# Hybrid streaming encoder: latent attention that loads its probabilities, and differential attention with its steps in another order

## The chip, the cores and the metric

The kernel runs on one core of a Trainium2 chip. The metric is the device time of one execution in microseconds (us), lower is better. Engines are named as the profile names them: PE is TensorE (PEld its weight loads), DVE is VectorE, ACT is ScalarE, POOL is GpSimd, and SP issues DMAs.

## The reference, cut to what matters

Two layers work on a prompt of 512 rows with 16 meta rows ahead of it, and on 8 streams of 16 new rows. The change touches the prompt's part of the two attentions; each has 8 heads, and each query sees its own chunk of 64 positions and all before it.

```python
# latent attention (MLA), per head h
s = (q_nope @ k_nope.T + q_pe @ k_pe.T) * scale          # 96 columns in all
p = softmax(where(mask, s, -inf))                        # over the visible keys
o = p @ v                                                # v has 64 columns
# differential attention, per head h, two maps m = 0, 1
s_m = (q_m @ k_m.T) * scale + bias(t5_bucket)
pd = softmax(s_0) - lam * softmax(s_1)
o = pd @ v                                               # v has 128 columns, then rmsnorm
# after both
m = sigmoid(gate_a) * P_a(o_a) + sigmoid(gate_b) * P_b(o_b)
```

## The kernel before, in words

Each engine has its own program, and counting semaphores order them. All of it is float32; the large projections are made of three products of high and low parts, and PE reads the high part `w_hi` (made by ACT, L1171) and the low part `w_lo` (made by DVE, L1620, once `w_hi` is there), split from a loaded block `w_raw` by the helper `split`. A block lies in one of two slots.

Both prompt attentions go through the heads in pairs, in a loop over `i2`; `u` counts the pair's eight units, four to a head. A unit is one tile of 128 queries and its visible keys: 144, 272, 400 or 528 of them for i = u % 4 = 0 to 3. I write unit 0 to unit 3 for a head's four. `step_after(i2, u, n, final)` names the unit that is n units further.

**Latent attention, `mla_prompt`** (att["mla"]). A unit's steps are: PE `scores` (L617) into PSUM; DVE `maxima` (L1678, scale, mask and row maximum into `ms`, then the negated maximum, L1680); ACT `exps` (L1208, with the row sums); DVE `finish` (L1687 reciprocal of the sums, L1689 the whole row of `ms` times it); PE `turn` (L628 the 16 meta keys, L630 one transpose for every 128 keys); ACT `transposed` (L1214, L1215, copies to `mla_eT`); PE `values` (L642, L644): the values of 64 columns are the loaded operand and the 128 transposed probabilities of each key tile are moved, in two passes each, and the result is the transposed output, 64 rows by 128 queries; DVE `outputs` (L1696) copies it to `obT`. The order on PE in unit u is scores(u+2), values(u-1), turn(u); on ACT transposed(u), exps(u+2); on DVE finish(u+1), outputs(u-1), maxima(u+2). Ahead of the stage PE forms the absorbed queries `q_abs` (L832, L833), behind it comes the latent attention of the streams, whose PE part waits for all of `out_done`.

**Differential attention, `diff_prompt`** (att["diff"]). A unit's steps are: PE `scores` of both maps (L687); DVE `maxima` (L1738 twice, L1741); ACT `exps` (L1239 twice); DVE `finish` (L1748, L1751, and L1753, which combines the two maps); PE `turn` (L700, L702); ACT `transposed` (L1246, L1247); PE `values` (L712, L714) into `d_out`; ACT `outputs` (L1256, L1257), which frees `d_out` for the next unit's values. Between these steps PE works on two blocks a head of another projection, `mix_part`, into one accumulator `d_acc`: in units 0 and 1 gate_b's block (eight products of `hn`), in units 2 and 3 the block of `P_b` (four products of `ob`). ACT `gate_b` (L1265, a tanh) empties `d_acc` in unit 2 and DVE `gated_b` (L1762) after unit 3, and PE waits for them before it starts the next block. ACT splits `w_hi` in units 0 and 2, and DVE `w_lo` in units 1 and 3.

The order within unit u is: PE mix_part, turn(u), scores(u+2), mix_part, values(u). ACT exps(u+1), in unit 2 gate_b, transposed(u), outputs(u-1), in even units the split. DVE maxima(u+1), in odd units the split, in unit 4 gated_b, finish(u). At a head's first unit `maxima` also writes a corner of the mask by a memset.

Of the kernel before, what the change touches and what calls it, by code (L numbers as in the profile page):

```python
# [18 lines left out]
ACT = mybir.ActivationFunctionType  # L19
AX = mybir.AxisListType.X  # L20
ds = bass.ds
# [72 lines left out]
def build(nc, x_prompt, x_sample, cache_a_k, cache_a_v, cache_b_ckv, cache_b_krope, state_ffn_conv,  # L94
# [6 lines left out]
    with ctx:  # L101
# [105 lines left out]
        assert names["keyT"][0] >= names["tok_out"][1]  # L207

# [322 lines left out]
        def _(e):  # L531
# [71 lines left out]
            def mla_prompt(l):  # L603
# [29 lines left out]
                def values(i2, u):  # L633
                    hh, i = divmod(u, QT)
                    step = l * H * QT + i2 * 2 * QT + u
                    if i == 0:
                        e.wait_ge(a["vs"], l * H + i2 * 2 + hh + 1)
                    e.wait_ge(a["pT"], step + 1)
                    e.wait_ge(a["out_done"], step - 1 if u else step)
                    e.sem_inc(past_wait, 1)  # L640
                    out = tq[VB * hh:VB * (hh + 1), u % 2, 0:P]
                    mm(out, mla_vs[0:META, hh, 0, :], mla_eT[0:META, u % 2, 0, :], start=True, stop=False)  # L642
                    for k in range(i + 1):
                        last = mm(out, mla_vs[:, hh, 1 + k, :], mla_eT[:, u % 2, 1 + k, :], start=False, stop=(k == i))  # L644
                    last.then_inc(a["out"], 1)

                def two_heads(i2, final):
                    for u in range(2 * QT):
                        then = step_after(i2, u, 2, final)
                        if then and u:  # L650
                            scores(*then)
                        if u:
                            values(i2, u - 1)
# [4 lines left out]
                    values(i2, 2 * QT - 1)  # L658
# [3 lines left out]
                with e.Fori(0, H // 2 - 1) as i2:  # L662
                    two_heads(i2, False)
                two_heads(H // 2 - 1, True)
# [497 lines left out]
        def _(e):  # L1162
# [37 lines left out]
            def mla_prompt(l):  # L1200
                a = att["mla"]

                def exps(i2, u):
# [4 lines left out]
                    act(ms[:, u % 2, 0:n], ms[:, u % 2, 0:n], ACT.Exp, bias=negmax[:, c:c + 1], accum_out=sums[:, c:c + 1]).then_inc(a["exp"], 1)  # L1208
# [21 lines left out]
            def diff_prompt(l):  # L1230
# [381 lines left out]
        def _(e):  # L1612
# [54 lines left out]
            def mla_prompt(l):  # L1667
# [14 lines left out]
                def finish(i2, u):  # L1682
                    n = META + P * (u % QT + 1)
                    c = 2 * (u % 2)
                    e.wait_ge(a["exp"], l * H * QT + i2 * 2 * QT + u + 1)
# [3 lines left out]
                    ts(ms[:, u % 2, 0:n], ms[:, u % 2, 0:n], recips[:, c:c + 1], None, ALU.mult).then_inc(a["p"], 1)  # L1689

                def outputs(i2, u):
                    hh, i = divmod(u, QT)
                    e.wait_ge(a["out"], l * H * QT + i2 * 2 * QT + u + 1)
                    e.sem_inc(past_wait, 1)
                    rows = slice(VB * hh, VB * (hh + 1))
                    copy(one(obT[rows, ds(i2, 1), i * P:(i + 1) * P]), tq[rows, u % 2, 0:P]).then_inc(a["out_done"], 1)  # L1696

                def two_heads(i2, final):
                    for u in range(2 * QT):
                        then = step_after(i2, u, 1, final)  # L1700
                        if then:
                            finish(*then)
                        if u:
                            outputs(i2, u - 1)
# [4 lines left out]
                    outputs(i2, 2 * QT - 1)  # L1709
# [4 lines left out]
                finish(0, 0)  # L1714
                e.drain()
                with e.Fori(0, H // 2 - 1) as i2:
                    two_heads(i2, False)
                two_heads(H // 2 - 1, True)

            def diff_prompt(l):  # L1720
# [43 lines left out]
                def two_heads(i2, final):  # L1764
                    for u in range(2 * QT):
                        then = step_after(i2, u, 1, final)
                        if then:
                            maxima(*then)
# [4 lines left out]
                        finish(i2, u)  # L1773
                        e.drain()
                    gated_b(i2, 1)
# [575 lines left out]
```

## Time and profile before

| | us |
|---|---|
| three runs | 3051.51, 3055.38, 3055.81; median 3055.38 |
| the profiled execution, its own time | 3043.57 |
| its span, first to last instruction | 3042.0 |
| mean granted clock of PE in it | 0.939 of full |
| PE busy (share of the span) | 2723.2 (90%) |
| PEld, DVE, ACT, POOL busy | 2505.8, 1467.0, 941.2, 252.0 |

Busy time is a sum over stages that have different limits, so it does not tell what a stage waits for. The granted clock is the share of full speed that PE was given; 1.00 is 2.4 GHz and 0.50 is 1.2 GHz. A timeline row gives the start, the duration of one instruction or of a run of equal ones, and in square brackets how long the engine was idle before it and what ended that.

### The profile page before, as it was taken

Reading aid. Unit: us, or ns where it says so; the run is one execution under the profiler, and the core shown is the slowest. Engines: PE = TensorE matmul, PEld = TensorE weight load, DVE = VectorE, ACT = ScalarE, POOL = GpSimd, SP = SyncE. Lnnn points to the kernel's source line nnn. Section 1 sums busy time; section 2 is a strip of 40 time slices with the busy share of each in tenths; the row PEclk is TensorE's granted clock in tenths of the full one; section 3 lists DMA queues with packets and bytes.
Section 4 is the critical chain, followed back from the end, with each engine's and each line's share of the span. In section 5 each row is a group of like instructions: output and inputs, shape, how many; then the busy total and the mean of one; then the engine's idle time right before and its main releaser. Section 6 shows DMA issues by size and latency. Waiting matters only on the chain.

```text
span 3042.0 us, 53054 instructions
## 1 busy us (share of the span) xinstructions
PE 2723.2 (90%) x17464; PEld 2505.8 (82%) x17464; DVE 1467.0 (48%) x2602; ACT 941.2 (31%) x2032; POOL 252.0 (8%) x684
## 2 busy tenths in 40 slices
PE   5898989789889899999988889997997999999996
PEld 5875879667689899999978568885776988999996
DVE  5635221244444674655657342213445347646375
ACT  3324223345421331322233332233453113323122
POOL 3100100110000010100001011011000001001010
PEclk8979989889999999999989899998999999999998
DMA  4220114411122222222123002234111222222222
GB/s 124 52 60 0 51 44 124 149 44 42 39 62 63 67 69 73 73 69 74 58 65 70 27 8 64 68 116 134 42 39 42 76 63 66 69 73 73 69 69 75
DMA packets 376797, 201.32 MB, mean 66 GB/s; under 512 B 66438, under 2 KB 368636, under 8 KB 376658
## 3 DMA queue, kind: packets, MB, share of 16 engines
q1 hardware_dynamic: 346722, 178.99, 21.0%
q10 hardware_dynamic: 25344, 12.27, 1.3%
q0 software_dynamic: 4592, 8.35, 0.9%
q8 instruction: 71, 1.16, 0.2%
q14 instruction: 68, 0.56, 0.1%
HBM read 183.84 MB, written 17.88 MB: 66 GB/s over the span
## 4 chain that ended last, share of the span: by engine, by line
PE 77%; DVE 6%; issue 6%; ACT 4%; DVEq 3%; DMA 2%; ACTq 1%; SPq 0%; POOL 0%; POOLq 0%
PE ps L547 21%; PE ps L551 20%; PE ps L548 20%; PE ps L687 1%; PE ps L644 1%; PE ps L714 1%; DVE rstd L1638 1%; DMA k_past<-in_cache_a_k 1%; ACT w_hi L1171 1%; PE ps L586 1%; PE ps L589 1%; PE ps L617 1%; PE ps L712 1%; DVEq L1749 1%; PE tp L702 1%
## 5 line engine op out<-in xcount | busy, mean ns | idle before, releaser
L547 PE MATMUL ps<-hn_hi,w_hi 128*128 128x328 f32 x2848 | 893.0, 320 | 13.7 <-DVE ob_lo L1937 7.7
L548 PE MATMUL ps<-hn_lo,w_hi 128*128 128x328 f32 x2848 | 878.3, 314 | 0.0
L551 PE MATMUL ps<-hn_hi,w_lo 128*128 128x328 f32 x2848 | 662.8, 315 | 0.0
L1620 DVE TENSOR_TENSOR w_lo<-w_raw,w_hi 128x1024 fp32r<-128x1024 f32 x300 | 366.9, 1223 | 511.4 <-ACT w_hi L1171 505.6
L1171 ACT ACTIVATE w_hi<-w_raw 128x1024 fp32r<-128x1024 f32 x300 | 316.7, 1057 | 849.0 <-PE ps L551 627.6
L547 PEld LDWEIGHTS ps<-hn_hi,w_hi 128*128 128x128 f32 x2848 | 539.1, 189 | 34.7 <-issue 29.8
L548 PEld LDWEIGHTS ps<-hn_lo,w_hi 128*128 128x128 f32 x2848 | 539.7, 190 | 0.2
L551 PEld LDWEIGHTS ps<-hn_hi,w_lo 128*128 128x128 f32 x2848 | 485.8, 189 | 0.0
L547 PE MATMUL ps<-s_hi,w_hi 128*128 128x328 f32 x704 | 220.7, 320 | 18.5 <-DVE w_lo L1620 14.0
L548 PE MATMUL ps<-s_lo,w_hi 128*128 128x328 f32 x704 | 220.3, 318 | 0.0
L551 PE MATMUL ps<-s_hi,w_lo 128*128 128x328 f32 x704 | 166.9, 320 | 0.0
L2055 DVE TENSOR_TENSOR hT<-ps,hT 128x656 f32 (+1 forms) x64 | 53.8, 841 | 223.4 <-PE ps L551 223.4
L547 PEld LDWEIGHTS ps<-s_hi,w_hi 128*128 128x128 f32 x704 | 135.8, 193 | 20.7 <-issue 20.7
L548 PEld LDWEIGHTS ps<-s_lo,w_hi 128*128 128x128 f32 x704 | 136.0, 193 | 0.0
L1738 DVE CUSTOM_DVE_ANT_0 d_s<-ps,d_bias 128x144 f32<-128x144 f32 (+3 forms) x128 | 59.9, 505 | 137.2 <-PE ps L687 136.7
L551 PEld LDWEIGHTS ps<-s_hi,w_lo 128*128 128x128 f32 x704 | 122.8, 193 | 0.0
L2281 POOL COPY st_out<-up 128x2 f32 x88 | 39.5, 448 | 786.6 <-ACTq L1562 786.6
L547 PE MATMUL ps<-oa_hi,w_hi 128*128 128x328 f32 x256 | 80.1, 319 | 21.4 <-DVE oa_lo L2030 21.4
L1239 ACT ACTIVATE d_s<-d_s,small 128x144 f32<-128x144 f32 (+3 forms) x128 | 72.4, 566 | 70.0 <-DVE small L1741 69.7
L547 PE MATMUL ps<-m_hi,w_hi 128*128 128x328 f32 x256 | 80.9, 322 | 8.6 <-DVE m_lo L2042 8.6
L2087 DVE SCALAR_TENSOR_TENSOR conv<-up,par,conv 128x672 f32<-128x672 f32 x88 | 81.4, 925 | 14.0 <-issue 12.2
L2089 DVE SCALAR_TENSOR_TENSOR conv<-up,par,conv 128x672 f32<-128x672 f32 x88 | 80.9, 919 | 12.7 <-issue 10.9
(333 smaller groups left out, 4130.7 us busy)
## 6 DMA issues: line engine op xcount, KB each, us to landing
w_raw<-in_w_in SPq DMA_DIRECT2D x98, 512.0 KB
w_raw<-in_w_up SPq DMA_DIRECT2D x88, 512.0 KB
w_raw<-in_w_down SPq DMA_DIRECT2D x32, 512.0 KB
out<-tok_out ACTq DMA_DIRECT2D x32, 256.0 KB, 2.3
k_past<-in_cache_a_k SPq DMA_DIRECT2D x16, 512.0 KB, 5.0
v_past<-in_cache_a_v SPq DMA_DIRECT2D x16, 512.0 KB, 3.5
w_raw<-in_w_a_br SPq DMA_DIRECT2D x16, 512.0 KB
w_raw<-in_w_out SPq DMA_DIRECT2D x16, 512.0 KB
```

The costliest lines, as they stand in the source:

```text
L547: mm(dst[:, c, :], w_hi[:, slot, k, :], x_hi[:, k, cols], start=(k == 0), stop=False)
L548: mm(dst[:, c, :], w_hi[:, slot, k, :], x_lo[:, k, cols], start=False, stop=False)
L551: last = mm(dst[:, c, :], w_lo[:, slot, k, :], x_hi[:, k, cols], start=False, stop=(k == nk - 1))
L586: mm(acc[:, slot, c, 0:HALF], w_hi[:, slot, k, :], x_hi[:, k, cols], start=(k == 0), stop=False)
L1171: act(w_hi[:, slot], w_raw[:, slot], ACT.Copy).then_inc(hi_done[slot], 1)
L1239: last = act(ds_[:, u % 2, m, 0:n], ds_[:, u % 2, m, 0:n], ACT.Exp, bias=negmax[:, c:c + 1], accum_out=sums[:, c:c + 1])
L1620: tt(w_lo[:, slot], w_raw[:, slot], w_hi[:, slot].bitcast(F32), ALU.subtract).then_inc(w_split[slot], 1)
L1738: e.tensor_tensor_reduce(ds_[:, u % 2, m, 0:n], d_scores[:, at:at + n], d_bias[:, hh, PM - n:PM], DIFF_SCALE, -3.0e38, ALU.add, ALU.max, m ...
L2055: tt(h, accs(s), h, ALU.add).then_inc(acc_free[s], 1)
L2087: stt(c, up[:, x, ag, 1:1 + CW], par[:, ds(f + 2 * FT, 1)], c, ALU.mult, ALU.add)
L2089: stt(c, up[:, x, ag, 2:2 + CW], par[:, ds(f + 4 * FT, 1)], c, ALU.mult, ALU.add).then_inc(up_used[x] if ag == 0 else gconv_done, 1)
L2281: copy(sout[:, 0:2, ds(t + ag * FT, 1)].rearrange("p r o -> p (r o)"), up[:, x, ag, PM:PM + 2]).then_inc(st_saved[x], 1)
```

## The change

In latent attention the probabilities are no longer scaled. `finish` and its semaphore are gone: `turn` waits for the exponentials, and `outputs` on DVE takes the reciprocal and scales the output (128 queries by 64 columns) on its way from PSUM into the new `o_tok`. For this `values` swaps its operands: the transposed probabilities (128 columns) are loaded, and the 64 columns of values are moved. The output then has queries on the partitions, so it has to be transposed: `values` does it for a pair of heads at once, one 128 by 128 tile in each of units 6 and 7 of a pair and units 0 and 1 of the next (`pair_tile`), DVE copies that tile to `obT`, and behind the last pair PE transposes two more tiles and DVE copies them. The row sums get four columns instead of two. The first pair is taken out of the loop.

In differential attention ACT issues `gate_b` ahead of `exps(u+1)`, and DVE issues `finish(u)` first, then the split and `gated_b`, and `maxima(u+1)` last.

```diff
# PE, mla_prompt
                 def turn(i2, u):
-                    e.wait_ge(a["p"], step + 1)
+                    e.wait_ge(a["exp"], step + 1)
...
-                def values(i2, u):
+                def values(i2, u, first):
...
-                    out = tq[VB * hh:VB * (hh + 1), u % 2, 0:P]
-                    mm(out, mla_vs[0:META, hh, 0, :], mla_eT[0:META, u % 2, 0, :], start=True, stop=False)
+                    tile = pair_tile(u, first)
+                    if tile is not None:
+                        mm(tq[:, u % 2, P:2 * P], o_tok[:, tile, :], ident, is_transpose=True, start=True, stop=True)
+                    out = tq[:, u % 2, 0:VB]
+                    mm(out, mla_eT[0:META, u % 2, 0, :], mla_vs[0:META, hh, 0, :], start=True, stop=False)
                     for k in range(i + 1):
-                        last = mm(out, mla_vs[:, hh, 1 + k, :], mla_eT[:, u % 2, 1 + k, :], start=False, stop=(k == i))
+                        last = mm(out, mla_eT[:, u % 2, 1 + k, :], mla_vs[:, hh, 1 + k, :], start=False, stop=(k == i))
...
+                e.wait_ge(a["out_done"], (l + 1) * H * QT)
+                e.sem_inc(past_wait, 1)
+                for i in range(2, QT):
+                    last = mm(tq[:, 0, (i - 1) * P:i * P], o_tok[:, i, :], ident, is_transpose=True, start=True, stop=True)
+                last.then_inc(a["p"], 1)
# new helper
+        def pair_tile(u, first):
+            return u - 6 if u >= 6 else (u + 2 if u < 2 and not first else None)
# ACT, diff_prompt
                     for u in range(2 * QT):
+                        if u % 4 == 2:
+                            gate_b(i2, u // 4)
                         then = step_after(i2, u, 1, final)
                         if then:
                             exps(*then)
-                        if u % 4 == 2:
-                            gate_b(i2, u // 4)
# DVE, mla_prompt
-                def finish(i2, u):
...
-                    ts(ms[:, u % 2, 0:n], ms[:, u % 2, 0:n], recips[:, c:c + 1], None, ALU.mult).then_inc(a["p"], 1)
-
-                def outputs(i2, u):
+                def outputs(i2, u, first):
...
+                    e.wait_ge(a["exp"], step + 1)
                     e.sem_inc(past_wait, 1)
                     e.reciprocal(recips[:, c:c + 1], sums[:, c:c + 1])
                     e.drain()
+                    e.wait_ge(a["out"], step + 1)
+                    e.sem_inc(past_wait, 1)
+                    tile = pair_tile(u, first)
+                    if tile is not None:
+                        copy(one(obT[:, ds(i2 if u >= 6 else i2 - 1, 1), tile * P:(tile + 1) * P]), tq[:, u % 2, P:2 * P])
+                    ts(o_tok[:, i, VB * hh:VB * (hh + 1)], tq[:, u % 2, 0:VB], recips[:, c:c + 1], None, ALU.mult).then_inc(a["out_done"], 1)
...
+                e.wait_ge(a["p"], l + 1)
+                e.sem_inc(past_wait, 1)
+                copy(obT[:, H // 2 - 1, 2 * P:], tq[:, 0, P:3 * P])
# DVE, diff_prompt
                         then = step_after(i2, u, 1, final)
-                        if then:
-                            maxima(*then)
+                        finish(i2, u)
                         if u % 2:
                             split(l, B_MB + 1 + u // 2, i2 * 2)
                         if u == 4:
                             gated_b(i2, 0)
-                        finish(i2, u)
                         e.drain()
+                        if then:
+                            maxima(*then)
```

## Rows read from the trace of the kernel before

**Rows 1.** The page, the chain that ended last by engine.
```profile
PE 77%; DVE 6%; issue 6%; ACT 4%; DVEq 3%; DMA 2%; ACTq 1%; SPq 0%; POOL 0%; POOLq 0%
```

**Rows 2.** Windows, latent stage of both layers: us, busy time of each engine, PEclk (granted clock), DMA share, GB/s.
```profile
212.00:313.00 101.00, 86.18 (x416) 53.54 (x416) 47.61 (x194) 41.24 (x130) 8.95 (x22) 0.80 0.00 1
1712.00:1805.00 93.00, 78.00 (x411) 48.78 (x410) 46.53 (x187) 39.95 (x130) 7.38 (x18) 0.88 0.00 1
```

**Rows 3.** Waits of PE, differential stage, layer 0: total us, times, longest.
```profile
PE tp L700 <- DVE d_s L1753: 10.5, 8, 1.4
PE ps L547 <- issue: 9.1, 8, 1.1
```

**Rows 4.** Timeline of PE, one head there: start, us, instruction, idle before it.
```profile
729.23 0.47 PE L551 MATMUL ps<-hn_hi,w_lo 128*128 128x328 f32 x2
731.89 0.39 PE L547 MATMUL ps<-ob_hi,w_hi 128*128 128x328 f32 x1 [1.14 <-issue]
738.50 0.27 PE L700 MATMUL tp<-consts,d_s 128*16 128x128 f32 x1 [1.31 <-DVE d_s L1753]
740.89 0.48 PE L712 MATMUL ps<-v_meta,d_eT 16*128 x2
755.98 0.39 PE L547 MATMUL ps<-ob_hi,w_hi 128*128 128x328 f32 x1 [1.14 <-issue]
```

**Rows 5.** Timeline of ACT, then of DVE, the same head.
```profile
731.10 0.69 ACT L1265 ACTIVATE mixed_b<-ps 128x656 f32 x1
734.73 1.04 ACT L1171 ACTIVATE w_hi<-w_raw 128x1024 fp32r<-128x1024 f32 x1
736.38 0.18 ACT L1239 ACTIVATION_READ_ACCUMULATOR d_s<-d_s,small 128x1 f32 x1
739.33 0.27 ACT L1246 ACTIVATE d_eT<-tp 16x128 f32<-16x128 f32 x1 [2.77 <-PE tp L702]
740.48 0.19 ACT L1257 ACTIVATION_READ_ACCUMULATOR o_sq<-ps,small  x1
...
734.14 0.31 DVE L1738 CUSTOM_DVE_ANT_0 d_s<-ps,d_bias 128x144 f32<-128x144 f32 x1 [2.99 <-PE ps L687]
735.91 1.23 DVE L1620 TENSOR_TENSOR w_lo<-w_raw,w_hi 128x1024 fp32r<-128x1024 f32 x1 [0.98 <-ACT w_hi L1171]
```

**Rows 6.** Timeline of PE, latent stage, layer 0: heads' first transposes, one wait, four transposes.
```profile
216.91 0.37 PE L628 MATMUL tp<-consts,ms 128*16 128x128 f32 x1 [0.92 <-DVE ms L1689]
233.01 0.38 PE L628 MATMUL tp<-consts,ms 128*16 128x128 f32 x1
...
256.82 0.28 PE L628 MATMUL tp<-consts,ms 128*16 128x128 f32 x1
262.81 0.40 PE L642 MATMUL ps<-mla_eT,mla_vs 16*64 16x128 f32 x2 [0.70 <-ACT mla_eT L1215]
264.06 0.60 PE L630 MATMUL tp<-consts,ms 128*128 128x128 f32 x4
...
267.02 0.28 PE L628 MATMUL tp<-consts,ms 128*16 128x128 f32 x1
278.05 0.28 PE L628 MATMUL tp<-consts,ms 128*16 128x128 f32 x1
```

**Rows 7.** Groups by line and form, then a timeline of PE in layer 0.
```profile
L644 PEld LDWEIGHTS ps<-mla_eT,mla_vs 128*64 128x64 f32 x320 | 38.1, 152 | 12.7 <-issue 12.7
...
591.24 0.33 PE L984 MATMUL ps<-mixer,d_e 128*128 128x64 f32 x2
```

**Rows 8.** Windows of PE: ahead of the latent stage in layer 1, then the end.
```profile
1698.00:1702.00 4.00, 3.64 (x33) 1.00 0.00 0
1706.00:1708.00 2.00, 2.00 (x11) 0.50 0.03 8
...
3031.00:3033.00 2.00, 2.00 (x12) 0.50 0.00 0
3035.00:3037.00 2.00, 1.69 (x14) 1.00 0.86 346
```

More of the change, by code:

```diff
@@ L640, in values, with two_heads @@
                     e.sem_inc(past_wait, 1)
-                    out = tq[VB * hh:VB * (hh + 1), u % 2, 0:P]
-                    mm(out, mla_vs[0:META, hh, 0, :], mla_eT[0:META, u % 2, 0, :], start=True, stop=False)
+                    tile = pair_tile(u, first)
[3 more added lines that the diff above has]
+                    mm(out, mla_eT[0:META, u % 2, 0, :], mla_vs[0:META, hh, 0, :], start=True, stop=False)
                     for k in range(i + 1):
-                        last = mm(out, mla_vs[:, hh, 1 + k, :], mla_eT[:, u % 2, 1 + k, :], start=False, stop=(k == i))
+                        last = mm(out, mla_eT[:, u % 2, 1 + k, :], mla_vs[:, hh, 1 + k, :], start=False, stop=(k == i))
                     last.then_inc(a["out"], 1)
-                def two_heads(i2, final):
+                def two_heads(i2, first, final):
                     for u in range(2 * QT):
@@ L652, in two_heads @@
                         if u:
-                            values(i2, u - 1)
+                            values(i2, u - 1, first)
                         turn(i2, u)
@@ L657, in two_heads @@
                         scores(*step_after(i2, 2 * QT - 1, 3, final))
-                    values(i2, 2 * QT - 1)
+                    values(i2, 2 * QT - 1, first)
                 for u in range(3):
                     scores(0, u, first=u < 2)
-                with e.Fori(0, H // 2 - 1) as i2:
-                    two_heads(i2, False)
-                two_heads(H // 2 - 1, True)
+                two_heads(0, True, False)
+                with e.Fori(1, H // 2 - 1) as i2:
+                    two_heads(i2, False, False)
+                two_heads(H // 2 - 1, False, True)
+                e.wait_ge(a["out_done"], (l + 1) * H * QT)
[3 more added lines that the diff above has]
+                last.then_inc(a["p"], 1)
             def diff_prompt(l):
@@ L1207, in exps @@
                     c = 2 * (u % 2)
-                    act(ms[:, u % 2, 0:n], ms[:, u % 2, 0:n], ACT.Exp, bias=negmax[:, c:c + 1], accum_out=sums[:, c:c + 1]).then_inc(a["exp"], 1)
+                    act(ms[:, u % 2, 0:n], ms[:, u % 2, 0:n], ACT.Exp, bias=negmax[:, c:c + 1], accum_out=sums[:, u % 4:u % 4 + 1]).then_inc(a["exp"], 1)
                 def transposed(i2, u):
@@ L1688, in finish, with two_heads @@
                     e.drain()
-                    ts(ms[:, u % 2, 0:n], ms[:, u % 2, 0:n], recips[:, c:c + 1], None, ALU.mult).then_inc(a["p"], 1)
-                def outputs(i2, u):
-                    hh, i = divmod(u, QT)
-                    e.wait_ge(a["out"], l * H * QT + i2 * 2 * QT + u + 1)
+                    e.wait_ge(a["out"], step + 1)
                     e.sem_inc(past_wait, 1)
-                    rows = slice(VB * hh, VB * (hh + 1))
-                    copy(one(obT[rows, ds(i2, 1), i * P:(i + 1) * P]), tq[rows, u % 2, 0:P]).then_inc(a["out_done"], 1)
-                def two_heads(i2, final):
+                    tile = pair_tile(u, first)
+                    if tile is not None:
+                        copy(one(obT[:, ds(i2 if u >= 6 else i2 - 1, 1), tile * P:(tile + 1) * P]), tq[:, u % 2, P:2 * P])
+                    ts(o_tok[:, i, VB * hh:VB * (hh + 1)], tq[:, u % 2, 0:VB], recips[:, c:c + 1], None, ALU.mult).then_inc(a["out_done"], 1)
+                def two_heads(i2, first, final):
                     for u in range(2 * QT):
-                        then = step_after(i2, u, 1, final)
-                        if then:
-                            finish(*then)
                         if u:
-                            outputs(i2, u - 1)
+                            outputs(i2, u - 1, first)
                         then = step_after(i2, u, 2, final)
@@ L1708, in two_heads @@
                         e.drain()
-                    outputs(i2, 2 * QT - 1)
+                    outputs(i2, 2 * QT - 1, first)
                 for u in range(2):
@@ L1713, in mla_prompt @@
                 e.drain()
-                finish(0, 0)
+                two_heads(0, True, False)
+                with e.Fori(1, H // 2 - 1) as i2:
+                    two_heads(i2, False, False)
+                two_heads(H // 2 - 1, False, True)
+                e.wait_ge(a["p"], l + 1)
+                e.sem_inc(past_wait, 1)
+                copy(obT[:, H // 2 - 1, 2 * P:], tq[:, 0, P:3 * P])
                 e.drain()
-                with e.Fori(0, H // 2 - 1) as i2:
-                    two_heads(i2, False)
-                two_heads(H // 2 - 1, True)
             def diff_prompt(l):
```

8 lines of the change are left out of this document (4 added, 4 removed).

## The prediction

> **What bounds the kernel now.** I read the page first: three quarters of the chain that ended last are PE [rows 1], so a microsecond counts where PE waits, and nowhere else. Then the windows of the stages that the diff touches [rows 2]: the latent stage takes 101 us in layer 0 and 93 us in layer 1, with DVE and ACT busy less than half of that, at a mean granted clock of 0.80 and 0.88. PE changes between its two levels in this stage, which matters below. Then the waits of PE in the differential stage of layer 0 [rows 3]: two kinds, eight times each, once a head, 10.5 and 9.1 us in all. The same view of layer 1 gives the same sums. Last the timelines, to see what stands behind each wait.
>
> One head of the differential stage lasts from 731.89 to 755.98, 24.09 us [rows 4], all at full clock. It has two idle times of PE. Ahead of 731.89 PE wants `d_acc` for the next block and waits 1.14 us for `gate_b`; ACT ran that at 731.10 [rows 5], although its block was complete at 729.23 + 0.47 = 729.70 [rows 4]: it had to do the exponentials of unit 3 first. Ahead of 738.50 PE waits 1.31 us for L1753, the combination of the two maps of unit 3 [rows 4]; DVE could only start on it after the split at 735.91, which itself waited for ACT's `w_hi` [rows 5]. PE has no other wait of size there, so without the two a head would take 24.09 - 1.14 - 1.31 = 21.64 us.
>
> **The differential stage, part by part.** Nothing is added; two steps are moved. `gate_b` ahead of the exponentials: the block is complete at 729.70, the tanh takes 0.69 [rows 5], so with 0.2 for the semaphores it is over at 730.6, and PE wants `d_acc` at 731.89 - 1.14 = 730.75. The wait goes, 1.14 a head. Unit 3's exponentials come 0.7 later, at about 732.1; their finish is then ready about 733.5, and the turn wants it at 738.50 - 1.14 - 1.31 = 736.05. That is covered by 2.5 us.
>
> `finish` ahead of the split and of the maxima: the 1.31 go too. But the maxima are now last, and the stall that goes makes them late next. In unit 3 they are those of the next head's first unit, and behind them in a row are that unit's exponentials on ACT, and on ACT behind these the copies of unit 3's transposes and the outputs of unit 2, which free `d_out`; PE's values of unit 3 wait for both. With PE 1.14 earlier, the split of `w_lo`, bound by ACT's `w_hi`, ends at 737.1 - 1.14 = 735.95. Then 0.2 for the memset and its drain and 0.79 for the maxima (734.14 to 735.91 - 0.98 = 734.93) give 736.95. PE wants to issue the scores of the unit after at about 736.7, and is held a few tenths. The exponentials take about 0.9 (w_hi ends near 735.7, the last read at 736.56) and end near 737.95; copies and outputs take 740.67 - 739.33 = 1.34 and end at 739.35 [rows 5]. PE wants to begin the values of unit 3 at 740.89 - 2.45 = 738.44 [rows 4] and gets them at 739.45. So 1.0 of the 2.45 us comes back as a wait at L712: 1.4 us a head, head length 22.65. In the other three units the chain has room: from unit 0's rows (0.79 for the maxima and 0.9 for the exponentials at 144 keys) I estimate under 5 us for maxima, exponentials and finish even at 528 keys, and the four chains of a head with its two splits come to some 18 us of its 21.64. The last head of a layer has no maxima to wait for and keeps 2.45. A layer gains 7 x 1.42 + 2.45 = 12.4, both 24.8 us. Bounds: 2 x (10.5 + 9.1) = 39.2 if nothing comes back [rows 3]; 7 us if twice as much does (16 heads at 0.45). I take 24.8.
>
> **The latent stage, part by part.** Swapping the operands leaves the count of passes, 2 for each of a unit's 2 to 5 groups of keys. Now a load of 64 columns takes 152 ns on average, hidden under 128 moved columns. The nearest row to the new form is L984, 128 by 128 loaded and 64 moved: two take 0.33 us, and one such matmul 0.22, so they are 0.11 apart [rows 7]. Four transposes, 128 loaded and 128 moved, take 0.60 with 0.28 for one, also 0.11 apart [rows 6]. So a pass costs the same: no gain on PE, and no loss. The Trainium skill, "TensorE: Matmul & The Clock Gate", section on loading the stationary operand, says that a load costs its columns over 1.2 GHz whatever the rows: 107 ns for 128 columns against 53 ns for 64, which the 0.11 us of L984 bears out; by a pitch of the moved columns alone one would have written off some 0.05 us on each of L644's 320 passes, 17 us, which that section rules out.
>
> Added on PE: 16 transposes a layer at 0.11, or 0.21 at the lower level: 1.8 to 3.4 us, plus at the end a scaled copy, two transposes and a semaphore, 0.6 us. Removed: 32 scalings of whole rows on DVE a layer. They are not PE's work, but at full clock they set its pace. A head takes 10.20 us (256.82 to 267.02) and the other of the pair 11.03 (267.02 to 278.05) [rows 6], because DVE runs a chain without overlap: maxima, wait for the exponentials, finish, outputs, next maxima; ACT then has exponentials in its queue when the transposes arrive, and PE waits for the copies, as at 262.81 (0.70 us) [rows 6]. Without finish the maxima start as soon as `turn` frees `ms`, about 0.8 us earlier. What stays is turn, copies (0.5 to 0.75 us), values: I estimate 0.13, 0.42 and 0.18 us less in units 1 to 3, 9.5 us a head, and no long second head. A pair saves 21.2 - 18.9 = 2.3, less 0.45 for its transposes. About two thirds of the stage is at full clock, so of 8 pairs some 5.5 gain 1.85 (10 us), and 2.5 at the lower level, where PE is the bound, lose 0.85 (2 us). First unit 0.7 earlier, end 0.6 later, twice, is nothing. I take 8 us; bounds are -5 (transposes and end, no other gain) and +15.
>
> Sum: 24.8 + 8 = 33 us. The profiled execution took 3043.57, so 3010.6 by its own measure; it lies 11.8 under the median of the runs, so against 3055.38 I say 3022.4, and write **3023**.
>
> **The rivals.** *The clock.* It ends on the slow side. In the latent stage PE changes level several times. Just ahead of it, in L832 and L833, PE has 128-column loads back to back and moves 128 and 16 columns by turns; PE is busy, and yet the clock goes from 1.00 at 1698 us to 0.50 at 1706 [rows 8]. The change puts just this, wide loads with few moved columns, into a third of the stage's PE time. If it makes PE sit at the lower level, a head takes what it took from 216.91 to 233.01, 16.1 us [rows 6], and 0.4 for transposes: 16 heads are 264 us against the 189 of the two windows less their starts, 75 us more, or 60 if that first head is a slow one; less 24.8 it is 3055 + 35 to 50, about 3098. It decides from 33 / 5.9, five or six heads more at the lower level, on; if half of the twelve heads or so that are now at full clock fell, 35 us more would give about 3057. Against it: those rows are 64 partitions high and not 128, the number of passes stays, and PE idles less. 16% for nearly all heads, 12% for half.
>
> The same page of the Trainium skill, in its Part 4 on PE-mode transpose, says that transpose mode does not count as PE activity for the clock. At the end of this kernel PE runs nothing but transposes and the clock rises from 0.50 to 1.00 [rows 8]; the trace disagrees, so I do not let the added transposes count against the clock.
>
> *The serial chain.* DVE's maxima, last in each unit, hold PE's scores in more units than unit 3, and most of the 2.45 us returns: gain 7 to 10 us in this stage, nothing in the other, about 3046. For it: each engine is in order and the margin of unit 1 is only 0.6 us; against it: the chain above. 12%.
>
> *The latent part brings nothing*, because the copies of ACT bind as before: 3055.4 - 24.8, about 3031. 8%.
>
> **How the numbers follow.** My forecast has 52%; its own range, from the bounds, is 3006 to 3040. This kernel's measurement tells 0.2%, 6 us, from no change. Forecast 52, latent nothing 8, chain 6 of its 12 with 4 same and 2 slower, half-clock case 4 each way, case of nearly all heads 16 slower: faster 0.70, same 0.08, slower 0.22. The range leaves out that last case and 4% below: 3006 to 3066.
>
> **What would show it.** In the differential stage: the wait of L547 gone, that of L700 gone, a new one of about 1 us at L712 with ACT's `o_sq` as its releaser, eight heads 22.6 us apart. In the latent stage: L644 0.11 us apart, heads near 9.5 to 10 us at full clock, the granted clock of the two windows at or above 0.80 and 0.88. I would be wrong if that clock falls to near 0.5, or if PE waits for L1741 ahead of L687 in most units.

## The result and the profile after

The changed kernel takes 3085.93 us (median of four runs, 3082.93 to 3088.64) against 3055.48 (3051.51 to 3055.81): ratio 1.0104, 95% interval 1.0081 to 1.0127. It is 1% slower, about 30 us, where I had forecast 33 us faster. The profiled execution of the changed kernel took 3087.99 us by its own measure, with a span of 3086.4 and a mean granted clock of 0.911.

First the page of the changed kernel, the chain that ended last by engine, against [rows 1], and the granted clock in 40 slices.

```profile
PE 81%; DVE 6%; issue 4%; ACT 4%; DVEq 2%; DMA 2%; ACTq 1%; SPq 0%; POOL 0%; POOLq 0%
...
PEclk8976889999999999999899559898998999999998
```

The chain holds more PE than before, 81% and not 77%, and no new engine took its place. Two slices just past the middle have a clock of 5 tenths: that is layer 1's latent stage. The windows of the latent stages, against [rows 2]; columns as there:

```profile
216.00:313.00 97.00, 91.78 (x384) 67.90 (x383) 33.96 (x154) 36.49 (x118) 7.41 (x18) 0.65 0.00 1
1721.00:1805.00 84.00, 82.14 (x278) 60.80 (x278) 24.84 (x112) 26.91 (x88) 6.63 (x16) 0.50 0.00 1
```

0.80 became 0.65 in layer 0, and in layer 1 what was 0.88 is 0.50, which means the lower level, 1.2 GHz, without a break. PE is busy for 82.14 of 84 us and gets through 278 matmul passes, where before it got through 411 in 93 us. Finer windows of the same kernel:

```profile
216.00:244.00 28.00, 27.12 (x93) 20.25 (x93) 8.05 (x36) 9.67 (x32) 1.84 (x4) 0.50 0.00 0
244.00:263.00 19.00, 16.65 (x98) 11.94 (x96) 9.10 (x43) 9.74 (x31) 2.47 (x6) 0.95 0.00 1
264.00:300.00 36.00, 35.35 (x122) 26.28 (x122) 10.98 (x50) 11.02 (x35) 2.47 (x6) 0.50 0.00 0
...
1750.00:1800.00 50.00, 49.02 (x167) 36.16 (x166) 14.98 (x69) 15.68 (x51) 3.70 (x9) 0.50 0.00 0
1800.00:1850.00 50.00, 46.64 (x164) 35.40 (x164) 13.34 (x59) 14.85 (x45) 1.86 (x5) 0.50 0.00 0
```

In layer 0 PE has the upper level twice, for some 17 us each time (from 246 us and again from 301 us), and loses it in between after heads in which it did the same work as before and after. The Trainium skill, "TensorE: Matmul & The Clock Gate", section on HAM oscillation, puts a clock lost in mid-kernel to stretches in which PE stands idle. These rows do not bear that out here: PE is busy for 49.02 of 50 us and stays at the lower level. The measurement decides.

The timeline of PE, against [rows 6]: a stage's first and last meta transposes in both layers, a pair of heads at the lower level, one at the upper, and values products at either level.

```profile
216.66 0.37 PE L633 MATMUL tp<-consts,ms 128*16 128x128 f32 x1 [0.23 <-ACT ms L1222]
247.23 0.27 PE L633 MATMUL tp<-consts,ms 128*16 128x128 f32 x1
251.21 0.66 PE L652 MATMUL ps<-mla_vs,mla_eT 128*128 128x64 f32 x4
253.54 0.88 PE L652 MATMUL ps<-mla_vs,mla_eT 128*128 128x64 f32 x6
257.26 0.27 PE L633 MATMUL tp<-consts,ms 128*16 128x128 f32 x1
319.30 0.42 PE L633 MATMUL tp<-consts,ms 128*16 128x128 f32 x1
1721.36 0.37 PE L633 MATMUL tp<-consts,ms 128*16 128x128 f32 x1 [0.24 <-ACT ms L1222]
1736.85 0.42 PE L633 MATMUL tp<-consts,ms 128*16 128x128 f32 x1
1753.02 0.42 PE L633 MATMUL tp<-consts,ms 128*16 128x128 f32 x1
1759.56 1.11 PE L652 MATMUL ps<-mla_vs,mla_eT 128*128 128x64 f32 x4
1763.02 1.54 PE L652 MATMUL ps<-mla_vs,mla_eT 128*128 128x64 f32 x6
1769.27 0.42 PE L633 MATMUL tp<-consts,ms 128*16 128x128 f32 x1
1845.13 0.42 PE L633 MATMUL tp<-consts,ms 128*16 128x128 f32 x1
```

A head takes 10.03 us at the upper level (247.23 to 257.26) and 16.2 at the lower. Two more values passes cost 0.88 - 0.66 = 0.22 us at the upper level, so they are 0.11 apart as before, and 1.54 - 1.11 = 0.43 at the lower, 0.21 apart. From first to last unit the stage has 102.6 us in layer 0 and 123.8 in layer 1. In the kernel before it had 90.7 (216.91 to 307.64) and 87.5 (1713.44 to 1800.92). That is 12 + 36 = 48 us more. The granted clock from first to last unit was 0.84 and 0.89 before, and is 0.67 and 0.50 now.

Last the waits of PE in layer 0's differential stage, against [rows 3], and the timeline of one head, against [rows 4].

```profile
PE ps L701 <- DVE small L1754: 8.5, 7, 1.3
PE ps L726 <- ACT o_sq L1271: 3.9, 9, 0.7
```
```profile
746.58 0.27 PE L714 MATMUL tp<-consts,d_s 128*16 128x128 f32 x1
748.45 0.73 PE L701 MATMUL ps<-d_ks,d_qs 64*128 64x272 f32 x4 [1.16 <-DVE small L1754]
750.66 0.45 PE L726 MATMUL ps<-v_meta,d_eT 16*128 x2 [0.39 <-ACT o_sq L1271]
...
769.63 0.27 PE L714 MATMUL tp<-consts,d_s 128*16 128x128 f32 x1
```

Both old waits are gone (10.5 and 9.1 us). The scores now wait for the maxima, 8.5 us, and the values for the output copies, 3.9 where it was 1.2. A head takes 23.05 us. First to last unit the stage has 177.5 us (638.07 to 815.54) and 178.1, against 187.5 and 187.2: 19 us less in the two layers. With +48 for the latent stages that is +29, close to the 30 between the medians. These lengths come from two single executions, though, whose spans differ by 44 us: the one of before lay 12 us under its median and the other 2 above. The missing 15 us stand in the stretches between the stages, whose code is almost wholly unchanged. The largest share, 9.5 us, is in the stretch from the last unit of the latent stage of layer 1 to the first turn of the differential stage: 307.8 us at a granted clock of 0.92 before, 317.3 at 0.88 now. The same stretch takes 307.8 to 319.5 us in the traces of all the kernels here, so part of the agreement with the medians is luck.

### The profile page after: what moved, and what is told of

Same layout as the page of the kernel before. It is cut to its first block, busy times and chain, and to the rows that moved or that the text cites. A ratio compares the mean times of both kernels' runs of the same rounds, so it can differ in the third digit from the quotient of the medians.

```text
span 3086.4 us, 53024 instructions
## 1 busy us (share of the span) xinstructions
PE 2798.0 (91%) x17496; PEld 2586.0 (84%) x17496; DVE 1454.9 (47%) x2568; ACT 942.9 (31%) x2032; POOL 261.2 (8%) x684
## 4 chain that ended last, share of the span: by engine, by line
PE 81%; DVE 6%; issue 4%; ACT 4%; DVEq 2%; DMA 2%; ACTq 1%; SPq 0%; POOL 0%; POOLq 0%
PE ps L552 21%; PE ps L556 20%; PE ps L553 20%; PE ps L652 2%; PE ps L622 2%; PE ps L701 1%; PE ps L728 1%; PE ps L650 1%; PE tp L635 1%; DVE rstd L1652 1%; DMA k_past<-in_cache_a_k 1%; PE ps L591 1%; PE ps L594 1%; PE ps L726 1%; DVE w_lo L1634 1%
## 5 line engine op out<-in xcount | busy, mean ns | idle before, releaser
L701 PE MATMUL ps<-d_ks,d_qs 64*128 64x16 f32 (+4 forms) x320 | 58.9, 455 | 31.2 <-DVE small L1754 22.7
```

What stands on the lines that cost most here:

```text
L701: last = mm(d_scores[:, at + lo:at + hi], d_qs[rows, hh, P * i:P * (i + 1)], d_ks[rows, hh, lo:hi], start=True, stop=True)
```

## The experiments

Two questions were open: what holds the clock down in the latent stages, and what each of the two moves in the differential stage is worth. Line numbers in the texts are those of the kernel whose latent attention the run has.

**1. The changed latent attention alone.** The differential stage's two orders are put back.

```diff
# against the changed kernel: ACT, then DVE, diff_prompt
-                        if u % 4 == 2:
-                            gate_b(i2, u // 4)
                         then = step_after(i2, u, 1, final)
                         if then:
                             exps(*then)
+                        if u % 4 == 2:
+                            gate_b(i2, u // 4)
...
-                        finish(i2, u)
+                        if then:
+                            maxima(*then)
                         if u % 2:
                             split(l, B_MB + 1 + u // 2, i2 * 2)
...
+                        finish(i2, u)
                         e.drain()
-                        if then:
-                            maxima(*then)
```

> The changed latent attention alone (probabilities loaded, outputs scaled and turned per pair); the differential stage is as before. Theory A, the clock: the loss is all here, because PE sits at its lower level through most of the two latent stages (in the changed kernel 326.2 - 216.7 = 110 us in layer 0 at two levels, and 131 us at 0.50 throughout in layer 1, where before had 97 and 92). Then this kernel stands about 13 + 39 = 52 us above before, 3105 us, less whatever the new form gives elsewhere, so 3095 to 3110, with heads of 16.2 us at 0.50. Theory B, the slow clock of the latent stages comes from the reordered differential stage or from where a run happens to stand: the two windows go back to a granted clock of 0.80 and 0.88 and this kernel is at or below before, 3045 to 3058 us.

Measured: 3101.68 us (3098.36 to 3111.44), ratio to before 1.0153 (1.0121 to 1.0185). First to last unit of the latent stage: 101.0 and 107.1 us against 90.7 and 87.5. So the change of the latent part by itself loses 43 us between the medians (47 by the ratio, 37 to 57). Of this, 10 + 20 = 30 us stand in the two stages; in its trace the stretches behind them are longer too, 325.3 and 319.5 us against 315.5 and 307.8. Its windows:

```profile
216.00:313.00 97.00, 91.37 (x385) 66.79 (x385) 34.75 (x160) 37.67 (x119) 7.56 (x19) 0.67 0.00 1
1721.00:1805.00 84.00, 77.58 (x346) 59.57 (x346) 29.40 (x126) 29.07 (x90) 8.15 (x21) 0.68 0.00 1
```

These are the windows of the changed kernel, and in layer 1 the stage here runs from 1738 to 1845 us. From first to last unit its clock is 0.69 in layer 0 and 0.63 in layer 1. Layer 1 has some 27 us at full clock, with two whole heads of 10.13 and 10.02 us, before it falls back to heads of 16.2; the changed kernel, with the same latent code, has none there.

**2. The reordered differential stage alone.** The changed kernel with the latent attention of before.

> The reordered differential stage alone (gate ahead of the exponentials, finish first and maxima last); the latent attention is as before. Theory A: it keeps what it shows in the changed kernel, first to last turn 177.4 and 178.2 us against 187.5 and 187.2 of before, so 19 us less than before, 3036 us (3030 to 3041), and the latent windows stay at 0.80 and 0.88. Theory B, that these 19 us are given back by the clock elsewhere (a busier PE is granted less): 3050 to 3060 us. By the recorded sum it would be 24.8 us, 3031.

Measured: 3035.99 us (3020.40 to 3052.15, ten runs), ratio 0.9925 (0.9898 to 0.9952). The stage has 177.9 and 178.0 us, heads of 23.05 and 23.2 by turns. The latent stages have 94.1 and 88.4 us, at a granted clock of 0.78 and 0.85 in the windows 216 to 313 and 1713 to 1805 us. This is theory A; by the ratio the gain is 23 us (15 to 31), by the stages' lengths 19.

**3. The changed kernel, values moved twice.** The 64 columns of values are read twice as the moved operand. The second half of each result is used by nothing.

```diff
-                    out = tq[:, u % 2, 0:VB]
+                    out = tq[:, u % 2, 0:P]
-                    mm(out, mla_eT[0:META, u % 2, 0, :], mla_vs[0:META, hh, 0, :], start=True, stop=False)
+                    mm(out, mla_eT[0:META, u % 2, 0, :], mla_vs[0:META, hh:hh + 1, 0, :].to_broadcast([META, 2, VB]), start=True, stop=False)
...
-                        last = mm(out, mla_eT[:, u % 2, 1 + k, :], mla_vs[:, hh, 1 + k, :], ...)
+                        last = mm(out, mla_eT[:, u % 2, 1 + k, :], mla_vs[:, hh, 1 + k:2 + k, :].to_broadcast([P, 2, VB]), ...)
```

> The whole changed kernel, but every values product of the latent attention moves its 64 columns twice, 128 moved columns instead of 64; the second half of the result is not used and the output is the same. Passes, loads and waits stay as in the changed kernel. Theory A, the clock goes by how much PE moves beside its wide loads: a pass stays at 0.11 us at full clock because the load sets it, and the two latent stages go back to a mean granted clock of 0.80 or more. With heads of 10.0 us at full clock they take what before took or less, so about 3055 - 19 = 3036 us, at best 3025. Theory B, the transposes, the new waits or the 128-column loads as such hold the clock down: heads of 16.2 us in layer 1 as in the changed kernel, 3086 us or somewhat more. Theory C, only part of it: between, 3050 to 3075.

Measured: 3036.36 us (3035.05 to 3038.46), ratio 0.9931 (0.9904 to 0.9958). The run is about 50 us faster than the changed kernel while it moves twice as many columns in these products. Windows, then a stretch of the timeline of PE:

```profile
216.00:313.00 97.00, 85.40 (x429) 60.96 (x428) 37.64 (x173) 42.08 (x130) 8.08 (x21) 0.85 0.00 1
1721.00:1805.00 84.00, 72.21 (x397) 54.29 (x396) 33.50 (x148) 35.01 (x109) 8.67 (x24) 0.90 0.03 7
```
```profile
253.26 0.94 PE L652 MATMUL ps<-mla_vs,mla_eT 128*128 128x128 f32 x6
...
256.14 1.16 PE L652 MATMUL ps<-mla_vs,mla_eT 128*128 128x128 f32 x8
```

The loads, the transposes, the waits and the order are those of the changed kernel, and six passes take 0.94 us where they took 0.88 (8 take 1.16, so a pass is still 0.11). Only the moved columns differ, and the clock is back at 0.85 and 0.90: first to last unit 88.4 and 87.3 us. From first to last unit, which in layer 1 is 1704 to 1792 us, the clock is 0.89 in both layers. Theory A holds and B is out. One number of theory A does not hold: a head at full clock takes 10.45 to 10.55 us and not 10.0, so the doubled columns cost half a microsecond a head where the clock is up.

**4. The latent attention of before, without the scaling.** The softmax scaling of the prompt's latent attention is left out; values stay loaded and probabilities moved, and no transpose is added.

```diff
# PE, mla_prompt, turn
-                    e.wait_ge(a["p"], step + 1)
+                    e.wait_ge(a["exp"], step + 1)
# DVE, mla_prompt
-                        then = step_after(i2, u, 1, final)
-                        if then:
-                            finish(*then)
                         if u:
                             outputs(i2, u - 1)
...
-                finish(0, 0)
```

> The kernel before, with the scaling of the latent attention's probabilities left out (neither the reciprocal nor the product is formed, and the turn waits for the exponentials); values loaded and probabilities moved as before, no added transposes, differential stage as before. The division by the softmax sums is therefore missing from the prompt's latent attention. Theory A (the clock goes by what PE moves): the clock of the latent windows stays at 0.80 and 0.88 or above, heads at full clock fall from 10.2 and 11.0 us to 9.5 to 10, and the total is 5 to 15 us below before, 3040 to 3050. Theory B (PE that waits less is granted less, whatever the operands): the windows fall towards 0.50 here too, and the total is 3080 or more.

Measured: 3050.26 us (3042.51 to 3061.66), ratio 0.9978 (0.9959 to 0.9996). Heads at full clock take 10.0 us, each of a pair. The windows 216 to 313 and 1721 to 1805 us stand at 0.80 and 0.85. So taking DVE's scaling away, which makes PE idle less, does not by itself put PE at the lower level. It also tells what the removal of the scaling brings with nothing added: 0.22%, 7 us (1 to 13), of which the stages' lengths in the one trace show 2 (88.7 and 87.6 us).

**5. Only the gate moved.** The ACT lines of the diff alone.

> Of the two moves in the differential stage only the gate's tanh goes ahead of the exponentials on ACT; DVE's order and the latent attention stay as before. Theory A (my prediction's terms): the 9.1 us a layer that PE waited for the gate go, and the wait for the combined maps stays or grows by what the exponentials come later; 14 to 18 us below before if nothing comes back. Theory B: DVE's order is the bound of the head, so the wait for the combined maps takes over what the gate gives up: the head stays at 24.1 us, a gain of 0 to 4 us.

Measured: 3031.27 us (3030.36 to 3041.86), ratio 0.9903 (0.9882 to 0.9924). Heads take 23.1 to 23.2 us; the stage has 179.4 and 178.6 us, 17 us less than before in the two layers, as theory A had it. The ratio gives more than either theory, 30 us (23 to 36). The clock accounts for much of the rest: three of the four executions here had a mean granted clock of 0.938 or 0.939, while the median of the executions of before beside them was 0.935. The fourth, the profiled one, had 0.933 and took 3041.86 us. The gate's wait is gone and the other one has not moved:

```profile
PE tp L700 <- DVE d_s L1753: 10.5, 8, 1.4
```

**6. Only DVE's order changed.** The DVE lines of the diff alone.

> Of the two moves in the differential stage only DVE's: finish first, maxima last; the gate and the latent attention stay as before. Theory A: the wait for the combined maps goes (10.5 us a layer) and the gate's wait stays (9.1 us); since PE is not early then, the maxima have more room and hold the scores less: 12 to 20 us below before. Theory B: the maxima behind the split give it all back (11.3 us of such waits a layer in the changed kernel): within 4 us of before.

Measured: 3071.30 us (3065.12 to 3091.11), ratio 1.0064 (1.0030 to 1.0099): slower, which neither theory had. The stage has 199.0 and 199.3 us, 12 more a layer than before. The waits of PE in layer 0's differential stage, then the timeline of all engines around one gate:

```profile
PE ps L547 <- issue: 16.6, 8, 2.6
PE ps L687 <- DVE small L1741: 4.1, 4, 1.3
```
```profile
731.19 0.17 DVE L1741 TENSOR_SCALAR small<-small 128x2 f32<-128x2 f32 x1
731.49 0.73 ACT L1239 ACTIVATE d_s<-d_s,small 128x528 f32<-128x528 f32 x1 [2.36 <-DVE small L1741]
...
732.94 0.69 ACT L1265 ACTIVATE mixed_b<-ps 128x656 f32 x1
...
733.73 0.39 PE L547 MATMUL ps<-ob_hi,w_hi 128*128 128x328 f32 x1 [2.08 <-issue]
```

The maxima come last in their unit, so those of unit 3 (528 keys) are complete only at 731.36. ACT idles 2.36 us for them, runs the two exponentials, and only then the gate's tanh, and PE waits 2.08 us for that where it had waited 1.14. With the gate still behind the exponentials, the move lengthens the wait that it does not address, 9.1 to 16.6 us a layer. With the scores' new wait, a head at full clock takes 25.3 us, 1.2 more than before, which is some 9 of the 12 us a layer. The other 3 are the clock: the stage is granted 0.94 of full speed where before had 1.00, and some heads take up to 27.95 us.

**7. The changed latent attention alone, values moved twice.** Run 1 with the edit of run 3.

> The changed latent attention with its values moved twice (128 moved columns, the second half unused), and the differential stage as before. It is the run with the changed latent attention alone plus the doubled columns. Theory A, the clock: it loses the 43 to 50 us of that run and ends at what the whole changed kernel with doubled columns says less its differential part, 3055 us within 8, with the windows at 0.80 or above in both layers. Theory B, the doubled columns helped only by chance of one kernel: one layer stays at 0.50, 3080 us or more.

Measured: 3058.82 us (3048.29 to 3071.02), ratio 0.9995 (0.9977 to 1.0013). Against run 1, 43 us from the doubled columns, 28 of them in the two stages. Against before, nothing: first to last unit 88.0 and 92.5 us, heads 10.4 to 10.6 at full clock, where before has 10.2 and 11.05 by turns. So the changed latent attention with its columns doubled neither gains nor loses. The doubling itself costs the half microsecond a head of run 3, so this does not show that the new form at full clock gains nothing: there its heads take 10.0 to 10.2 us (the changed kernel and run 1).

**8. Before, with more columns moved ahead of the stage.** The second product of the absorbed queries moves 128 columns, of which 112 are not used.

```diff
-  mm(tq[:, h % 2, k * 144:k * 144 + P], ukT[...], qbT[0:NOPE, h, NEW:T], ...)
-  last = mm(tq[:, h % 2, k * 144 + P:k * 144 + 144], ukT[...], qbT[0:NOPE, h, 0:META], ...)
+  mm(tq[:, h % 2, k * 256:k * 256 + P], ukT[...], qbT[0:NOPE, h, NEW:T], ...)
+  last = mm(tq[:, h % 2, k * 256 + P:k * 256 + 256], ukT[...], qbT[0:NOPE, h, 0:P], ...)
...
-  copy(q_abs[:, :, h, :], tq[:, h % 2, 0:288].rearrange("p (k n) -> p k n", k=KC))
+  copy(q_abs[:, :, h, :], tq[:, h % 2, :].rearrange("p (k n) -> p k n", k=KC)[:, :, 0:P + META])
```

> The kernel before with one edit ahead of the latent stage: the absorbed queries' second product moves 128 columns instead of 16 (the other 112 are not used). It tests the same theory in another place. Theory A (PE's clock falls where wide loads go with few moved columns): the stretch of the absorbed queries stays at 1.00 instead of falling to 0.50 ahead of the latent stage, the stage starts at full clock, and its first heads take 10.2 to 11 us instead of 16.1; 2 x (6 to 15) us gained here, total 3025 to 3045 us. Theory B (the clock falls there for another reason, such as where the run stands): the same fall at the same place, and 3050 to 3060 us.

Measured: 3045.32 us (3037.80 to 3055.79), ratio 0.9956 (0.9938 to 0.9975). Windows of this run, around the absorbed queries of layer 0, then of layer 1:

```profile
200.00:204.00 4.00, 4.00 (x37) 3.93 (x35) 1.89 (x5) 0.00 (x0) 0.00 (x0) 1.00 0.00 0
204.00:208.00 4.00, 3.00 (x20) 2.78 (x20) 1.37 (x3) 0.00 (x0) 1.41 (x4) 0.85 0.00 0
208.00:212.00 4.00, 3.06 (x7) 1.00 (x6) 1.69 (x9) 2.30 (x5) 0.40 (x1) 0.50 0.02 4
...
1690.00:1694.00 4.00, 4.00 (x27) 3.98 (x26) 1.37 (x3) 0.00 (x0) 0.00 (x0) 0.70 0.00 0
1694.00:1698.00 4.00, 4.00 (x21) 4.00 (x20) 1.07 (x3) 0.00 (x0) 0.00 (x0) 0.50 0.00 0
```

Inconclusive as to the cause. It is faster, and in layer 0 the products stay at 1.00, where before fell to 0.62 in the window 200 to 204 us; the latent stage begins at 211.33, 5.6 us earlier. But in layer 1 the clock falls in the middle of these products as before, although every one of them now moves 128 columns, and in both layers the stage's first head is still mostly at the lower level (14.7 us at a mean of 0.57, where before had 16.1 in layer 0 and 14.8 in layer 1). Moved columns are therefore not all that the clock goes by in this place. In the trace the two stages are 1 us shorter together than before. The gain of 14 us by the ratio goes with a median granted clock of 0.939, against 0.935 for the executions of before beside them.

**9 to 12. What the parts are worth together.** Run 9 has the latent attention of before, the gate moved, and DVE's order in the differential stage as below; run 10 adds the latent attention of run 3; run 11 adds run 8's edit to that; run 12 is run 3 with DVE's order of before.

```diff
# DVE, diff_prompt, against the changed kernel
                         finish(i2, u)
-                        if u % 2:
-                            split(l, B_MB + 1 + u // 2, i2 * 2)
                         if u == 4:
                             gated_b(i2, 0)
                         e.drain()
                         if then:
                             maxima(*then)
+                        if u % 2:
+                            split(l, B_MB + 1 + u // 2, i2 * 2)
```

> Differential stage with the gate ahead and, on DVE, finish, gated_b, then the next unit's maxima, and the split of w_lo behind them; latent attention as before. Theory A: in the reordered stage the scores wait 1.16 us and the values some 0.5 a head only because the maxima stand behind the 1.23 us split and its wait for w_hi. With the split last the head goes from 23.15 to about 21.6 us, PE waiting for neither, and w_lo comes some 1.2 us later, which its product can bear: 2 x 11 to 12 us below the run with the reordered stage alone, 3010 to 3018 us. Theory B: w_lo is then late for the third product, and the wait moves there (PE waiting for DVE's w_lo ahead of the products): no gain over 23.15 a head, 3030 to 3040 us.

> The changed latent attention with its values moved twice, and the differential stage with the split last. Theory A: as the whole changed kernel with doubled columns, 3036 us, less what the split's place gives, 3012 to 3020 us. Theory B (w_lo late): 3033 to 3040 us.

> As the run before it, and in addition the absorbed queries' second product moves 128 columns instead of 16, of which 112 are not used. On the kernel before this edit was worth 14 us, 6 to 7 of them seen ahead of layer 0's latent stage and nothing at the same place of layer 1. Theory A (the clock): 5 to 15 us below the run without it, about 3005 us. Theory B: what it gave on the kernel before was the scatter of the clock between executions: within 3 us of it.

> The changed latent attention with its values moved twice, the gate's tanh ahead of the exponentials, and DVE's order in the differential stage as before. Theory A: finish first brings nothing on top of the gate (heads of 23.15 us with it and without it), so this stands with the whole changed kernel with doubled columns, 3036 us within 6. Theory B: the recorded terms add up, so it lacks finish's share and stands 8 to 15 us above it, 3044 to 3051 us.

| run | median us (range) | ratio to before, 95% | differential stages, us |
|---|---|---|---|
| 9 split last | 3016.13 (3012.30 to 3018.67) | 0.9862 (0.9823 to 0.9901) | head 21.6 |
| 10 the same, values twice | 3014.01 (3011.22 to 3020.77) | 0.9863 (0.9823 to 0.9904) | head 21.6 |
| 11 the same, absorbed queries too | 3006.79 (3002.98 to 3019.99) | 0.9844 (0.9798 to 0.9890) | head 21.6 |
| 12 gate alone, values twice | 3038.03 (3027.57 to 3049.89) | 0.9948 (0.9925 to 0.9971) | 178.7 and 179.3, head 23.1 |

Run 9's waits of PE, from 625 to 840 us, hold no wait for maxima, gate, finish or `w_lo`; of the head's loop only this is left, and it was there before the change too:

```profile
PE ps L712 <- ACT o_sq L1257: 1.2, 2, 0.7
```

The head of 21.6 us is the 21.64 that the prediction worked out as the head without waits. The split of `w_lo` (1.23 us on DVE) behind the maxima delays nobody. Run 12 is level with run 3, as theory A had it: on top of the gate, finish first brings 1 to 2 us a layer in the stage (177.5 us in run 3) and nothing that the times can tell. Runs 9 and 10 are level too: the latent part with doubled columns adds nothing. The 7 us of run 11 over run 10 lie within the two intervals and are not certain; its range is wide.

## Why the prediction was wrong

**The step that failed** is the latent stage's "About two thirds of the stage is at full clock". I took the new form's heads to be shared between the two levels as the old form's were, and put the case that they are not down as a rival with 16% for nearly all heads and 12% for half. Layer 1 was the first of these, layer 0 about the second. The term of +8 us gained was 48 us lost in the stages by the traces, and 43 in run 1 by the medians. The reasons I set against the rival (rows 64 partitions high and not 128, the same number of passes, less idle PE) were differences between the row and the case and not measurements. Run 3 turns the result round with the moved columns alone, in the whole kernel, and run 7 in the latent part alone; run 4 shows that less idle time with the old operands does no such harm. So it is shown that this stage, with 128-column loads and 64 moved columns in its values, is granted the lower level for most of its time, and with 128 moved columns is not. How deep it falls is not settled by the code of the stage alone: 0.67 and 0.50 in the changed kernel, 0.69 and 0.63 in run 1. What exactly the chip weighs stays open, and run 8 warns against making it a rule of moved columns alone.

The rival's price, 264 us for both stages against 189 and about 3098 us in all, was of the right kind: a head at the lower level costs 16.2 us against my 16.1 + 0.4. It came out lower, 3086, with part of layer 0 at full clock: 48 us more in the two stages, where the rival had 60 to 75.

**"A pass costs the same"**: right at either level, 0.11 us at the upper and 0.21 at the lower. The price was not in the pass but in the level at which it is run.

**The gain at full clock**, 9.5 us a head, estimated from DVE's chain: mis-sized. It measured 10.0 to 10.2 in the changed kernel and in run 1, and 10.0 in run 4, where nothing but the scaling is gone; the long second head of a pair (11.03) did vanish. A pair of heads at full clock therefore gains about 1.1 us with its added transposes, and not 1.85. The whole removal of the scaling is worth 7 us (run 4), and less than 13. With doubled columns the clock returns but half a microsecond a head is paid for them, and nothing is left (run 7). The rival "latent brings nothing" has the number of that form, 3031 forecast and 3036 measured in run 3, but not its reason, copies of ACT that bind as before. No run shows the new form at full clock throughout without the doubling.

**The differential stage**, 24.8 us: 19 by the traces, and by run 2's ratio 23 with an interval of 15 to 31, so within the bounds of 7 to 39. The chain was the one described: in unit 3 maxima and exponentials come late behind the split, and part of the 2.45 us returns. Its size was off, and its place. I had 1.0 of it return, all at L712 of before; 1.16 return at the scores, where I allowed "a few tenths", and 0.39 at the values, the output copies behind the late exponentials. So 23.05 to 23.2 us a head and not 22.65. The rival of the serial chain had the place right and the extent wrong.

**The split of the 24.8 between its two moves** was never asked, and that hid the main thing. The terms were added as if each stood for itself, 1.14 for the gate and 1.31 for finish. The gate alone gives 17 of the 19 us (run 5), finish first gives 1 to 2 us a layer on top of it (run 12) and costs 12 us a layer without it (run 6), some 3 of them through the clock. What the finish move wins at the turn it loses at the next scores, until the split goes behind the maxima as well; then the 2.45 us are there in full (run 9).

**The summing**: the terms for both stages and the medians agree (+48 - 19 = +29, measured 30.5), in part by luck, since the two traces themselves differ by 44 us. The prediction's term for the differential part alone gives 3055.4 - 24.8 = 3030.6, against 3036.0 in run 2.

## What to carry to other kernels

When an edit changes which operand is loaded and how many columns are moved, price it at both levels of the clock and ask at which one the new mix will run. Where a row shows the clock falling in work of the new kind, that outweighs an argument that the case is a little different, and doubling the moved columns of a load-bound product is a cheap trial, since here it cost half a microsecond a head at full clock and gave back 43 to 50 us. When two moves on two engines aim at neighbouring waits, try each by itself: the one may pay for both, and the other may only move the wait to whatever was put last. And before a difference of some 10 us in 3000 is given to an edit, compare the granted clocks of the executions.

## What the runs showed of the chip that I had not expected

A PE that was busy 49.02 of 50 us was held at the lower level for the whole of a 124 us stage, and the same program moving twice the columns in its values products ran that stage at 0.89. In the kernel before, the absorbed queries' products of layer 1 fell from 1.00 to 0.50 [rows 8], and with eight times the columns in every second one they fell too (run 8, 0.70 and then 0.50), while those of layer 0 then did not. And the level reached in the same code differs between layers: in run 2 the latent stage has 94.1 us in layer 0 and 88.4 in layer 1. Run 2's ten executions range from 3020.40 to 3052.15 us, and the time goes with the mean granted clock of each: the fastest had 0.940, the slowest 0.929, and the five above 3036 us all had 0.933 or less. The clock lost makes up the range: 1 - 0.940 of 3020 us is 181 us, 1 - 0.929 of 3052 us is 217, 36 us more, by an estimate that counts all of the loss as time of PE. Which stretches change level from one execution to the next is not shown, since one of the ten has a trace.
